# A two-layer encoder trunk with hierarchical experts on one core: nine weight slots in place of eight, expert batches written out

### What is the reference?

```python
def reference(x, ...):
    h = x
    for layer in range(2):
        hn = rms_norm(h, norm_mix_g[layer])
        if layer % 2 == 0:
            h = h + hybrid_lru_mlstm_mixer(hn, ab_w_in[0], ab_w_out[0], ...)    # (1024 x 3080), (1024 x 1024)
        else:
            h = h + diff_attention(hn, diff_w_qkv[0], diff_w_o[0], ...)         # (1024 x 3072), (1024 x 1024)
        h = h + hierarchical_moe(rms_norm(h, norm_ffn_g[layer]), ...)
    return rms_norm(h, final_norm_g)

def hierarchical_moe(xn, w_group, b_group, w_expert, b_expert, w_up, w_down):
    ...                                        # top-1 of 4 groups, then top-2 of its 8 experts -> gates
    for e in range(32):
        h = t @ w_up[e]                        # (256 x 1024) @ (1024 x 1024)
        h = silu(h[:, :512]) * h[:, 512:]
        y = y + gates[:, e:e + 1] * (h @ w_down[e])    # (256 x 512) @ (512 x 1024)
    return y
```

### What does the change do?

The ring gets a ninth slot. Its 16 KB in each partition come from the scratch that is set aside for dynamic DMAs, which shrinks from 16 KB to 256 bytes. Every step now reuses the slot of the ring step nine back. Since 9 does not divide the 24 steps of a loop body, the loops over expert batches are written out on all four engines that have them, and the expert index, the slot and the semaphore value are constants in every batch. `EXTRA` stays the same step with the same wait. The first steps whose slot has not been used wait for nothing: there are nine of them now, and the ninth is the first expert step of layer 0.

```diff
-SLOTS = 8
+SLOTS = 9
 SLOT = 4096
...
-PAIR = 2 * MOE_STEPS
...
 def slot_user(step):
     return max(n for n in range(step) if n % LAYER_STEPS != EXTRA and ring_turn(n) == ring_turn(step) - SLOTS)
...
-            def packed(layer, i, par):                                    # SyncE
-                base = layer * LAYER_STEPS + MIX_STEPS + par * MOE_STEPS
-                e0 = i * (2 * EB) + par * EB
+            def packed(layer, batch):
+                base = layer * LAYER_STEPS + MIX_STEPS + batch * MOE_STEPS
+                e0 = batch * EB
                 for n in range(MOE_STEPS):
                     w, k = (moe_w_up, n) if n < KT else (moe_w_down, n - KT)
                     if base + n == layer * LAYER_STEPS + EXTRA:
...
-                    else:
-                        sp.wait_ge(steps_done, i * PAIR + (slot_user(base + n) + 1))
-                    sp.dma_start(slot_e(base + n), w[layer, bass.ds(e0, EB), k * P:(k + 1) * P, :]
+                    elif base + n >= SLOTS:
+                        sp.wait_ge(steps_done, slot_user(base + n) + 1)
+                    sp.dma_start(slot_e(base + n), w[layer, e0:e0 + EB, k * P:(k + 1) * P, :]
                                  .rearrange("e p n -> p e n")).then_inc(loaded(base + n), 16)
...
             def experts(layer):
-                packed(layer, 0, 0)
-                packed(layer, 0, 1)
-                with sp.Fori(0, NB // 2 - 1) as i:
-                    packed(layer, i, 2)
-                    packed(layer, i, 3)
+                for b in range(NB):
+                    packed(layer, b)
...
-    nc = bacc.Bacc("TRN2", target_bir_lowering=False, num_devices=1)
+    nc = bacc.Bacc("TRN2", target_bir_lowering=False, num_devices=1, dynamic_dma_scratch_size=256)
```

More of the change, by code:

```diff
@@ L388, in loaded, with wait_slot @@
             return slot_loaded[ring_turn(step) % SLOTS]
-        def wait_slot(eng, step, i=0):
+        def wait_slot(eng, step):
             if step % LAYER_STEPS == EXTRA:
@@ L394, in wait_slot @@
             else:
-                eng.wait_ge(slot_loaded[ring_turn(step) % SLOTS],
-                            i * (16 * PAIR // SLOTS) + 16 * (ring_turn(step) // SLOTS + 1))
+                eng.wait_ge(slot_loaded[ring_turn(step) % SLOTS], 16 * (ring_turn(step) // SLOTS + 1))
         block = ctx.enter_context(nc.Block())
@@ L766, in gather, with packed @@
                 ins.then_inc(gather_full, 1)
[L768 to L772, removed]
+            def packed(layer, batch):
+                base = layer * LAYER_STEPS + MIX_STEPS + batch * MOE_STEPS
+                b = layer * NB + batch
+                g = layer * (NB + 1) + batch
+                buf = batch % 2
                 for n in range(KT):
-                    j = par * MOE_STEPS + n
                     if n % GH == 0:
                         pe.wait_ge(gather_free, g * 2 + (n // GH + 1))
-                    wait_slot(pe, base + j, i)
+                    wait_slot(pe, base + n)
                     for half in range(NH):
@@ L780, in packed @@
                             ins = pe.matmul(hy[half][e * CAP:(e + 1) * CAP, :], xg[:, buf, n, e * CAP:(e + 1) * CAP],
-                                            slot_e(base + j)[:, e, half * HALF:(half + 1) * HALF],
+                                            slot_e(base + n)[:, e, half * HALF:(half + 1) * HALF],
                                             start=(n == 0), stop=(n == KT - 1), skip_group_check=True)
@@ L802, in packed @@
                 for n in range(FT):
-                    j = par * MOE_STEPS + KT + n
-                    wait_slot(pe, base + j, i)
+                    j = KT + n
+                    wait_slot(pe, base + j)
                     for half in range(NH):
@@ L1104, in _, with packed @@
             step_done()
-            def packed(layer, i, par):
-                b = i * 2 + (layer * NB + par)
-                steps = i * (2 * MOE_STEPS) + (layer * LAYER_STEPS + MIX_STEPS + par * MOE_STEPS)
+            def packed(layer, batch):
+                b = layer * NB + batch
+                steps = layer * LAYER_STEPS + MIX_STEPS + batch * MOE_STEPS
                 act.wait_ge(steps_done, steps + KT)
@@ L1536, in places @@
                 dve.tensor_tensor(sel, slot_no[:, :].unsqueeze(1).unsqueeze(1).broadcast_to([P, TT, EB, CAP]),
-                                  rankm[:, :, bass.ds(e0, EB)].unsqueeze(3).broadcast_to([P, TT, EB, CAP]),
+                                  rankm[:, :, e0:e0 + EB].unsqueeze(3).broadcast_to([P, TT, EB, CAP]),
                                   ALU.is_equal).then_inc(sel_ready, 1)
@@ L1542, in weigh @@
                 dve.wait_ge(sel_ready, g + 1)
-                dve.tensor_tensor(selg, sel, gates[:, :, bass.ds(e0, EB)].unsqueeze(3)
+                dve.tensor_tensor(selg, sel, gates[:, :, e0:e0 + EB].unsqueeze(3)
                                   .broadcast_to([P, TT, EB, CAP]), ALU.mult).then_inc(selg_ready, 1)
@@ L1554, in take_gathered, with packed @@
                     .then_inc(gather_free, 1)
[L1556 to L1560, removed]
+            def packed(layer, batch):
+                b = layer * NB + batch
+                g = layer * (NB + 1) + batch
+                done = layer * LAYER_STEPS + MIX_STEPS + batch * MOE_STEPS
+                e0 = batch * EB
                 weigh(e0, g, b)
@@ L1565, in packed @@
                     .then_inc(sgt_ready, 1)
-                take_gathered(layer, g + 1, 1 - par % 2, 0)
-                take_gathered(layer, g + 1, 1 - par % 2, 1)
+                take_gathered(layer, g + 1, 1 - batch % 2, 0)
+                take_gathered(layer, g + 1, 1 - batch % 2, 1)
                 dve.wait_ge(steps_done, done + KT)
```

### What does the profiler show before the change?

One profiled execution on the slowest core, in us unless ns is written; L12 is line 12 of the kernel. 1 busy time (PEld: TensorE's weight loads), 2 busy tenths in 40 slices (PEclk: granted clock), 3 DMA queues, 4 the chain that ended last, 5 costly groups with the idle time before them and its releaser, 6 DMA issues.

```text
span 1252.9 us, 12218 instructions
## 1 busy us (share of the span) xinstructions
PE 932.7 (74%) x5125; PEld 428.6 (34%) x5125; DVE 210.9 (17%) x487; ACT 109.5 (9%) x261; POOL 15.6 (1%) x35
## 2 busy tenths in 40 slices
PE   7999987676676757575799989966565767676765
PEld 5867552122222212121386745422111212121212
DVE  5534320000010101010113344101010101010102
ACT  1312200000000000000102322000000000000001
POOL 1000000000000000000010000000000000000000
PEclk9999989777878787878799998998999777787877
DMA  9933559999999999999995315799999999999996
GB/s 322 394 149 135 201 233 409 409 409 409 409 410 409 410 410 409 410 410 410 402 387 225 135 67 202 300 409 409 409 409 409 409 410 410 410 410 409 410 410 259
DMA packets 121429, 440.17 MB, mean 351 GB/s; under 512 B 5732, under 2 KB 5936, under 8 KB 121392
## 3 DMA queue, kind: packets, MB, share of 16 engines
q1 hardware_dynamic: 120192, 439.08, 89.0%
q10 hardware_dynamic: 1200, 0.56, 0.2%
HBM read 438.58 MB, written 1.05 MB: 351 GB/s over the span
## 4 chain that ended last, share of the span: by engine, by line
SPq 41%; PE 29%; DMA 23%; DVE 3%; issue 2%; ACT 1%; POOL 0%; POOLq 0%; DVEq 0%
SPq L444 41%; DMA ring<-in_moe_w_up 17%; PE bank L634 10%; DMA ring<-in_moe_w_down 6%; PE bank L780 4%; PE bank L645 3%; PE bank L730 3%; PE bank L763 2%; PE bank L950 1%; PE bank L807 1%; PE bank L818 1%; PE bank L906 1%; PE bank L601 1%; PE bank L924 0%; DMA h<-in_x 0%
## 5 line engine op out<-in xcount | busy, mean ns | idle before, releaser
L780 PE MATMUL bank<-ring,arena 128*32 128x512 f32 x2016 | 307.7, 741 | 201.9 <-DMA ring<-in_moe_w_up 201.9
L780 PEld LDWEIGHTS bank<-ring,arena 128*32 128x32 f32 x2016 | 60.3, 121 | 404.6 <-DMA ring<-in_moe_w_up 287.3
L807 PE MATMUL bank<-ring,arena 128*32 128x512 f32 x1024 | 153.7, 751 | 50.8 <-DMA ring<-in_moe_w_down 39.8
L634 PE MATMUL bank<-xT,ring 128*128 128x256 f32 x576 | 126.6, 380 | 1.6 <-DVE xT L1261 1.5
L634 PEld LDWEIGHTS bank<-xT,ring 128*128 128x128 f32 x576 | 108.7, 190 | 16.9 <-issue 2.6
L763 PEld LDWEIGHTS bank<-arena,xs 128*128 128x128 f32 x576 | 94.8, 259 | 45.1 <-issue 44.6
L1551 DVE TENSOR_TENSOR arena<-bank,cols 128x512 f32<-128x512 f32 x36 | 24.9, 692 | 495.3 <-PE bank L763 495.3
L763 PE MATMUL bank<-arena,xs 128*128 128x128 f32 x576 | 101.3, 349 | 0.7 <-DVE small L1518 0.7
L807 PEld LDWEIGHTS bank<-ring,arena 128*32 128x32 f32 x1024 | 34.5, 131 | 159.8 <-issue 83.2
L1111 ACT ACTIVATE arena<-bank 128x512 f32<-128x512 f32 x16 | 9.6, 597 | 632.7 <-PE bank L780 632.7
L818 PE MATMUL bank<-arena 128*128 128x512 f32 x128 | 60.7, 618 | 0.0
(11 more groups left out here) (230 smaller groups left out, 454.4 us busy)
## 6 DMA issues: line engine op xcount, KB each, us to landing
ring<-in_moe_w_up SPq DMA_DIRECT2D x126, 2048.0 KB, 23.7
ring<-in_moe_w_down SPq DMA_DIRECT2D x64, 2048.0 KB, 23.8
ring<-in_ab_w_in SPq DMA_DIRECT2D x6, 2048.0 KB, 17.7
ring<-in_diff_w_qkv SPq DMA_DIRECT2D x6, 2048.0 KB, 21.1
ring<-in_ab_w_out SPq DMA_DIRECT2D x2, 2048.0 KB, 20.0
arena<-in_moe_w_up SPq DMA_DIRECT2D x2, 2048.0 KB, 7.7
ring<-in_diff_w_o SPq DMA_DIRECT2D x2, 2048.0 KB, 20.0
h<-in_x SPq DMA_DIRECT2D x2, 512.0 KB, 4.6
```

The costliest lines, as they stand in the source:

```text
L634: ins = pe.matmul(bank_of(name)[:, c * S:(c + 1) * S], w[:, k, n:n + P], xT[:, k, :], start=(k == 0), stop=(k == KT - 1))
L780: ins = pe.matmul(hy[half][e * CAP:(e + 1) * CAP, :], xg[:, buf, n, e * CAP:(e + 1) * CAP], slot_e(base + j)[:, e, half * HALF:(half + 1) ...
L807: ins = pe.matmul(hy[half][e * CAP:(e + 1) * CAP, :], hT[:, n, e * CAP:(e + 1) * CAP], slot_e(base + j)[:, e, half * HALF:(half + 1) * HAL ...
```

### What were the times without the change?

| what | value |
|---|---|
| time, median of 3 runs | 1255.71 us (1254.99 to 1256.9) |
| span of the profiled execution | 1252.9 us |
| TensorE (PE) busy | 932.7 us, 74% |
| VectorE (DVE) busy | 210.9 us, 17% |
| ScalarE (ACT) busy | 109.5 us, 9% |
| data moved by DMA | 440.17 MB, mean 351 GB/s |
| share of the 16 DMA engines, main queue | 89.0% |
| instructions in the span | 12218 |

### Faster or slower?

Run time stayed within half a per cent, down by 0.29%.

| | before | changed |
|---|---|---|
| time, median of 20 runs each | 1257.19 us (1254.16 to 1263.63) | 1254.32 us (1250.05 to 1256.92) |
| ratio to before, 95% interval | | 0.9971 [0.9958, 0.9985] |
| span of the profiled execution | 1252.9 us | 1253.6 us |

The ratio is worth 3.6 us, between 1.9 and 5.3 us. The forecast was 9.6 us (1255.7 to 1246.1). The profiled execution of the changed kernel took 1255.41 us, 1.1 us above its median, so its span shows none of the gain. The stages inside it show where the gain arises and where it goes.

What follows compares the result with a forecast made beforehand. The prediction took the expert stages as bound by DMA at 409 to 410 GB/s, with idle DMA time in the mixers because the ring is full. Sum: 1255.7 - 10.2 + 0.6 = 1246.1 us; forecast 1246 us, range 1243.2 to 1250.

Steps and rivals of the forecast that it cites:

- The expert stages are bound by DMA, and the slot fills idle time ahead of them: Expert stages at 409 to 410 GB/s; one more step loaded while the mixers leave DMA idle, 5.12 us per layer.
- The second gain adds to the first: Layer 1: mixers on TensorE unchanged, only starting earlier, so its 5.12 us adds to layer 0's, -10.2 us in all.
- The term of the code: Instruction queue: 0.4 MB more at 409.5 GB/s costs 1 us at most, TensorE's stalls hiding behind weights; +0.6 us in the sum.
- The rival: Expert batches: instruction fetches queue behind weights, stalling TensorE or SyncE about 1 us in twelve more batches; about 1258 us; slower 0.03.

### Why was the prediction wrong: the written-out code took back most of what the slot gave?

The main cause: the ninth slot gave its 10.2 us, and writing the loops out cost about 8, of which 5 are one jump of TensorE to code that had not yet been fetched and 3 are DMA engines held up by fetches of code. The kernel became 0.29% faster, 3.6 us (1.9 to 5.3), where 9.6 were forecast.

- **The expert stages are bound by DMA, and the slot fills idle time ahead of them: right.** The changed kernel moves 409 to 410 GB/s through both. With the writing out kept and only the slots put back to eight, the stages took 458.8 and 458.9 us; with nine, 453.6 and 453.6. That is 5.2 and 5.3 us, against 5.12 forecast from 2.097 MB at 409.5 GB/s. The part of the stage in which the DMA engines work without a break holds 86 transfers in place of 87 and is 5.1 and 5.2 us shorter (450.4 to 445.2, 450.3 to 445.1).
- **The second gain adds to the first: right,** as the same figures show in layer 1.
- **The term of the code, 0.6 us and at most 1: this step failed.** It counted bytes. The extra bytes came to 0.24 MB (0.70 against 0.46), 0.6 us at that rate, but bytes were not the cost. It assumed that TensorE's stalls hide behind the weights; that is so inside the stages, where with the code written out the first DMA engine ended the unbroken part as early as before (446.8 us in both layers against 447.0 and 446.8), and not between the layers, where TensorE itself is on the chain.
  - *The jump.* TensorE skips the unused dense code at the end of layer 0. This took 0.35 us before and 6.29 us in the changed kernel. TensorE stood for 4.49 us, the clock fell to its lower level (0.50 granted, 1.2 GHz), and the way from the last output matmuls to layer 1's first projection grew from 9.2 to 14.2 us, so 5.0 us. With 180 instructions put ahead of the jump and nothing else changed, the jump took 0.35 us, that way 9.2 us, and the kernel 1247.69 us. With 40 and 130 instructions the jump took 6.20 and 6.24 us. In the five executions whose jump at the end of layer 0 was long, one packet of code (the 16 KB packets of the profile's queue q8, a page of 256 instructions each) started 3.5 to 3.8 us after the jump began, and the jump ended 1.4 us after that packet had been moved; the short jumps have no packet inside. The Trainium skill, "Runtime: NRT & Kernel Launch", section "Instruction fetch mechanics", says that a taken branch whose target lies outside the current window of two pages forces a fetch of the target page before execution goes on. The trace agrees that such a branch waits for its page: 6.2 us with one packet inside, 0.35 us with none.
  - *The engines that fetch.* With eight slots the written-out code made the unbroken part of the stages 1.5 and 1.6 us longer (448.9 to 450.4, 448.7 to 450.3), and with 130 instructions more 1.7 and 1.6. Eight pages of code more in layer 1, waits met long ago, made it another 1.4 us longer there, 446.5 against 445.1 us, with layer 0 at 445.2 in both, and put the last DMA engine 5.0 us behind the first in place of 3.5. A transfer has landed only when its slowest engine is done. The kernel before fetched no code from 375.4 to 625.3 us.
- **The rival (about 1 us of stall in each of twelve more batches, 1258 us): the right mechanism in the wrong place.** There was one stall at the layer's end that counted, and the batches hid theirs.
- **The sum.** 1257.2 - 10.2 + 5.0 + 3.1 is 1255.1 us; the median was 1254.32.

What stays open: the whole times move by more than these terms. Written out with eight slots the kernel was 10.8 us slower than before (7.4 to 14.2), where the terms give 8.1. Its span was 14.0 us longer; beside the 4.5 of the turn between the layers and the 3.0 of the expert stages, 4.0 lie in the two stages bound by TensorE, whose code had not changed, and 1.9 in the last w_down step of each layer, which took 2.9 and 2.7 us at a granted clock of 0.62 and 0.68 in place of 1.9 us at 1.00. Nine slots with the jump mended were 10.4 us faster (7.2 to 13.8), where the terms give 7.1, which is also the difference of the two spans. And the kernel with the jump moved by 130 instructions, which left it at 6.2 us, took 1248.48 us all the same. Over all kernels the stages bound by TensorE took between 157.9 and 161.7 us in layer 0 and between 152.0 and 155.8 us in layer 1; whether moving the code changed when the clock fell, or chance did, was not settled. Nor was it settled why 130 instructions left the page to be fetched at the jump: where the pages begin is not in the trace. The trace doesn't name the DMA engine of a packet, so that a second round over the same eight makes the step to 3.5 us is inferred from the landings.

### What carries over to other kernels?

Writing out a loop is priced by where its code is fetched, not by its bytes: look for jumps on the path of an engine that is then the bottleneck, for a fetch of code that starts while the jump lasts, and for fetches beside saturated weight traffic. One more buffer in a ring is worth one transfer for each idle stretch that it shortens, and that term came out as reckoned here. When a median moves the right way, look in the profile whether the cause moved too: the shift by 130 instructions gained about 6 us (1254.32 to 1248.48) and had not touched its target. And when a stage differs by 1 us between two executions, split off the part that its limit sets: here the stages moved by 1.4 us with the same code, and their unbroken part by less than 0.1.

### What did the runs show of the hardware?

- A taken jump of TensorE took 0.33 to 0.36 us with no packet of code inside it. With one inside it took 6.0 to 6.3 us while the DMA engines were saturated, and the packet started 3.5 to 3.8 us after the jump began. At the kernel's end, with the weights all loaded, the jumps of the kernels shifted by 130 and 180 took 3.6 us, off the path, and the packet started after 1.0 to 1.1 us. So under saturated weight traffic a fetch of code starts some 2.6 us later.
- TensorE ran a loop of 973 instructions, 3.8 pages, without fetching any of it again: q8 had no packet from 375.4 to 625.3 us. The same section of the Trainium skill gives TensorE room for 2048 instructions, and a loop of 973 that stays fits that; the remark in it that only two pages are held does not hold for TensorE here.
- A packet of 16 KB on q8 took 1.03 to 1.11 us in the saturated stages and left one DMA engine some 1.5 us behind for the rest of a saturated stage. Further packets that put other engines as far behind cost nothing; the landings moved only when one engine fell behind a second time, to 3.5 us.
